# Earlier weight sums, later decay scalars, a divided split and finer waits in a hybrid decoder layer

**Profiler page.** The page is one execution under the profiler, slowest core; times in us unless marked ns, Lnnn a source line. Parts: engine busy times, 40 slices in busy tenths (PEclk is TensorE's granted clock), DMA queues, the critical chain, the costliest instruction groups (busy, mean ns, idle before and its releaser), DMA issues.

```text
span 1160.5 us, 20055 instructions
## 1 busy us (share of the span) xinstructions
PE 1115.2 (96%) x8476; PEld 971.6 (84%) x8476; DVE 777.0 (67%) x925; ACT 445.6 (38%) x597; POOL 441.3 (38%) x286
## 2 busy tenths in 40 slices
PE   6979999999999999999999999999979999999996
PEld 5879899988998887878887766888879899989985
DVE  5998379946977576543445277646897379937963
ACT  6443144423434434311123366524443234414432
POOL 0463068505733000313101188613363169406812
PEclk9989999999999999999899899999989999999998
DMA  6243223333322231122102101032223233332321
GB/s 220 73 121 127 88 92 94 119 100 105 100 82 95 104 102 45 38 79 107 37 12 64 36 3 35 4 98 84 73 87 131 73 110 108 110 109 74 101 82 73
DMA packets 33438, 98.45 MB, mean 85 GB/s; under 512 B 3536, under 2 KB 8144, under 8 KB 31696
## 3 DMA queue, kind: packets, MB, share of 16 engines
q1 hardware_dynamic: 33072, 97.26, 25.7%
q10 hardware_dynamic: 288, 0.08, 0.0%
HBM read 95.24 MB, written 2.10 MB: 84 GB/s over the span
## 4 chain that ended last, share of the span: by engine, by line
PE 89%; DVE 6%; ACT 2%; issue 1%; POOL 1%; DMA 0%; DVEq 0%; POOLq 0%; ACTq 0%
PE bank L581 25%; PE bank L583 24%; PE bank L582 24%; PE bank L1967 3%; PE bank L1734 2%; PE bank L1765 2%; PE bank L1750 1%; DVE c_sb L1029 1%; DVE w_lo L973 1%; PE bank L2025 1%; DVE cv L1478 1%; PE bank L2021 1%; PE bank L2019 1%; PE bank L2014 1%; PE bank L1392 1%
## 5 line engine op out<-in xcount | busy, mean ns | idle before, releaser
L581 PE MATMUL bank<-hb_hi,w_hi 128*128 128x256 f32 x1064 | 299.1, 281 | 16.2 <-DVE w_lo L900 13.6
L582 PE MATMUL bank<-hb_lo,w_hi 128*128 128x256 f32 x1064 | 298.4, 280 | 0.0
L583 PE MATMUL bank<-hb_hi,w_lo 128*128 128x256 f32 x1064 | 298.3, 280 | 0.0
L581 PEld LDWEIGHTS bank<-hb_hi,w_hi 128*128 128x128 f32 x1064 | 201.7, 190 | 17.3 <-issue 7.0
L582 PEld LDWEIGHTS bank<-hb_lo,w_hi 128*128 128x128 f32 x1064 | 203.7, 191 | 0.3
L583 PEld LDWEIGHTS bank<-hb_hi,w_lo 128*128 128x128 f32 x1064 | 201.2, 189 | 0.0
L581 PE MATMUL bank<-act_hi,w_hi 128*128 128x512 f32 x448 | 178.9, 399 | 10.0 <-DVE w_lo L913 10.0
L582 PE MATMUL bank<-act_lo,w_hi 128*128 128x512 f32 x448 | 178.2, 398 | 0.0
L583 PE MATMUL bank<-act_hi,w_lo 128*128 128x512 f32 x448 | 178.1, 398 | 0.0
L894 ACT ACTIVATE w_hi<-raw 128x1536 fp32r<-128x1536 f32 (+1 forms) x67 | 108.7, 1623 | 178.8 <-PE bank L583 178.8
L900 DVE TENSOR_TENSOR w_lo<-raw,w_hi 128x1536 fp32r<-128x1536 f32 (+1 forms) x67 | 158.1, 2360 | 16.0 <-ACT w_hi L894 15.3
(11 more groups left out here) (296 smaller groups left out, 1716.6 us busy)
## 6 DMA issues: line engine op xcount, KB each, us to landing
raw<-in_gate_up SPq DMA_DIRECT2D x43, 1024.0 KB, 5.4
raw<-in_w_in SPq DMA_DIRECT2D x13, 1024.0 KB, 4.9
raw<-in_down SPq DMA_DIRECT2D x8, 1024.0 KB, 5.2
raw<-in_down SPq DMA_DIRECT2D x16, 512.0 KB, 4.2
raw<-in_down SPq DMA_DIRECT2D x8, 768.0 KB, 4.2
raw<-in_w SPq DMA_DIRECT2D x8, 512.0 KB, 4.3
x<-in_x SPq DMA_DIRECT2D x4, 512.0 KB, 7.3
raw<-in_w_out SPq DMA_DIRECT2D x4, 512.0 KB, 4.7
```

What stands on the lines that cost most here:

```text
L581: pe.matmul(out_ap, wh, xh, start=first, stop=False)
L582: pe.matmul(out_ap, wh, xl, start=False, stop=False)
L583: return pe.matmul(out_ap, wl, xh, start=False, stop=last)
```

**Timings so far.**

- time, median of 3 runs: 1152.88 us (1151.11 to 1153.15)
- profiled execution, own time: 1162.3 us
- its span in the profile: 1160.5 us
- PE busy: 1115.2 us (96%)
- DVE busy: 777.0 us (67%)
- ACT busy: 445.6 us (38%)
- POOL busy: 441.3 us (38%)
- chain that ended last: PE 89%, DVE 6%, ACT 2%

**Task.**

```python
def swiglu(x, w_gate, w_up, w_down):
    return (jax.nn.silu(x @ w_gate) * (x @ w_up)) @ w_down

def gated_delta_chunked(q, k, v, g, beta):      # one of the two head groups, chunks of 64
    ...
    g = jnp.cumsum(g..., axis=-1)               # decay within a chunk
    decay = jnp.where(tril, jnp.exp(jnp.where(tril, diff, 0.0)), 0.0)
    lower = jnp.where(strict, jnp.einsum('bhnid,bhnjd->bhnij', kb, k) * decay, 0.0)
    t_mat = lax.linalg.triangular_solve(eye + lower, eye, ...)
    ...

x = x + 0.5 * swiglu(rmsnorm(x, ffn1_norm), w_gate, w_up, w_down)
y = rmsnorm(x, mix_norm) @ w_in                 # q, k, v, z, a, b and the attention's parts
...                                             # causal conv + silu on q, k, v; attention
x = x + jnp.concatenate([o_gdn, o_nsa], axis=-1) @ w_out
x = x + 0.5 * swiglu(rmsnorm(x, ffn2_norm), ...)
```

**Patch.**

1. GpSimd makes the sums of the second seven-product step (`FFN[f][PLAIN + 1]`) with `pool_first_sums` as well: three of the four sums come before the wait for the plain step ahead of it. The wait for five split activation blocks is dropped.
2. VectorE's `dve_scalars` moves from after step 5's convolutions to after step 6's evictions; the chunk sums (the first half of `dve_scalars_end`) move ahead of the last convolution.
3. The split of the first output weights is made in four pieces of 512 columns in slots 23 to 26.
4. The recurrence's first job no longer waits for all twelve convolved tiles: the later jobs wait for four, eight and twelve of them.

```diff
-SPLIT_SLOT = 24
+SPLIT_SLOTS = {23: 0, 24: 1, 25: 2, 26: 3}
...
+        def early_done(st):
+            return 8 * st.f + 4 * (1 + FFN[st.f].index(st) - PLAIN)
...
         def pool_first_sums(pool, st):
             pool.wait_ge(raw_landed[par], 16 * (st.step // 2 + 1))
             pool.tensor_tensor(S[1], A[3], A[2], ALU.add).then_inc(s_early, 1)
             pool.tensor_tensor(S[2], A[1], A[3], ALU.subtract).then_inc(s_early, 1)
-            pool.wait_ge(s_early, 4 * st.f + 1)
+            pool.wait_ge(s_early, early_done(st) - 3)
             pool.tensor_tensor(S[1], S[1], A[1], ALU.subtract).then_inc(s_early, 1)
-            pool.wait_ge(s_early, 4 * st.f + 3)
+            pool.wait_ge(s_early, early_done(st) - 1)
             pool.tensor_tensor(S[3], A[0], S[1], ALU.subtract).then_inc(s_early, 1)
             pool.wait_ge(step_done, splits(st.step) - 1)
-            pool.wait_ge(s_early, 4 * st.f + 4)
+            pool.wait_ge(s_early, early_done(st))
             pool.tensor_tensor(S[0], A[3], A[2], ALU.add).then_inc(s_sum, 4)
...
         def pool_ffn(pool, f):
             pool_first_sums(pool, FFN[f][PLAIN])
-            pool.wait_ge(hb_lo_dve, 7 * f + 5)
-            for st in FFN[f][PLAIN + 1:]:
+            pool_first_sums(pool, FFN[f][PLAIN + 1])
+            for st in FFN[f][PLAIN + 2:]:
...
+                if m == FULL_STEPS - 1:
+                    dve_scalars(dve)
                 if m + 2 < FULL_STEPS:
                     dve_split(dve, MIX0 + m + 2)
...
                         t = 2 * conv_pair(m) + ab
+                        if t == CONV_EVACS - 1:
+                            dve_chunk_sums(dve)
                         dve.wait_ge(proj_evac, t + 1)
...
-                if m == 5:
-                    dve_scalars(dve)
...
-        def dve_scalars_end(dve):
+        def dve_chunk_sums(dve):
             dve.wait_ge(cum_mm, 1)
             dve.tensor_copy(gcl[:, :], banks[6][:, 288:320]).then_inc(gcl_ready, 1)
...
+        def dve_scalars_end(dve):
             dve.wait_ge(tiny_dve, 9)
...
+        def act_out_piece(act, piece):
+            par, c = OUT0 % RING, slice(piece * SEQ, (piece + 1) * SEQ)
+            if piece == 0:
+                act.wait_ge(job_done, NJ)
+                act.wait_ge(wout_landed[0], 128)
+                act.wait_ge(raw_landed[par], 16 * (OUT0 // RING + 1))
+                act.wait_ge(step_done, splits(OUT0) - 1)
+            act.activation(w_hi[:, par, c], raw[:, par, c], ACT.Copy).then_inc(hi_ready if piece == 3 else piece_hi, 1)
+
+        def dve_out_piece(dve, piece):
+            par, c = OUT0 % RING, slice(piece * SEQ, (piece + 1) * SEQ)
+            dve.wait_ge(*((hi_ready, splits(OUT0) + 1) if piece == 3 else (piece_hi, piece + 1)))
+            dve.tensor_tensor(w_lo[:, par, c], raw[:, par, c], w_hi[:, par, c].bitcast(F32),
+                              ALU.subtract).then_inc(lo_ready if piece == 3 else piece_lo, 1)
...
-            if i == SPLIT_SLOT:
-                act.wait_ge(job_done, NJ)
-                act.wait_ge(wout_landed[0], 128)
-                act_split(act, OUT0)
+            if i in SPLIT_SLOTS:
+                act_out_piece(act, SPLIT_SLOTS[i])
...
-            if i == SPLIT_SLOT:
-                dve_split(dve, OUT0)
+            if i in SPLIT_SLOTS:
+                dve_out_piece(dve, SPLIT_SLOTS[i])
...
             if name == "g_arg" and p == 0:
-                pe.wait_ge(kqv_ready, 12)
                 pe.wait_ge(gcl_ready, 1)
                 pe.wait_ge(compact_ready, 2)
...
+            elif name == "kk" and p == 0:
+                pe.wait_ge(kqv_ready, 4)
+            elif name == "kq" and p == 0:
+                pe.wait_ge(kqv_ready, 8)
...
+                if name == "v_tok" and tt == 0 and h == 0:
+                    pe.wait_ge(kqv_ready, 12)
...
                 pe.wait_ge(lo_ready, splits(OUT0 + o) + 1)
+                if o == 0:
+                    pe.wait_ge(piece_lo, 3)
```

More of the change, by code:

```diff
@@ L473, in build @@
         sq_summed = sem("sq_summed")
+        piece_hi = sem("piece_hi")
+        piece_lo = sem("piece_lo")
         last_half = sem("last_half")
@@ L955, in act_split_sum @@
             if st is FFN[st.f][PLAIN] and half:
-                act.wait_ge(s_early, 4 * st.f + 4)
+                act.wait_ge(s_early, early_done(st))
             else:
@@ L969, in dve_split_sums @@
             if st is FFN[st.f][PLAIN] and half:
-                dve.wait_ge(s_early, 4 * st.f + 4)
+                dve.wait_ge(s_early, early_done(st))
             else:
```

**Outcome.** Run time went down by 0.57%.

| | before | after |
|---|---|---|
| time, median of 8 runs each | 1154.58 us (1148.95 to 1166.42) | 1147.12 us (1145.25 to 1148.77) |
| ratio, 95% interval | | 0.9943 (0.9924 to 0.9962) |
| profiled execution: own time, span | 1162.3, 1160.5 us | 1146.84, 1145.0 us |
| PE busy | 1115.2 us (96%) | 1105.0 us (97%) |

The change makes the kernel faster by 0.57%, which is 6.6 us of 1154.58 (0.38 to 0.76%).

A forecast was written before the change was run, and what follows sets the result against it. TensorE was taken to set the time, busy for 1115 of 1160 us, so only its waits could be saved. Gains of 2 + 0.5 + 2 = 4.5 us gave 1148.4 us, between 1142.5 and 1153.0.

The forecast's parts named there:

- Feed-forward starts: Fifth seven-product step of each feed-forward: early sums cut TensorE's 6.8 us wait; gain 1 us each, 2 us in all.
- the count of what comes and what goes: In each feed-forward, 2.6 us of idling and one collision go, three collisions of about 1.0 us come: gain 1 us.
- End of the projection: At the input projection's end a 2.9 us wait vanishes but mostly reappears at the recurrence's fourth job: gain 0.5 us.
- Attention: In attention, quarter pieces of about 0.6 us replace the undivided split, for which TensorE waits 2.6 us: gain 2 us.

**Why the prediction was right in its total, and which steps missed.**

The main cause of the gain is the early sums: GpSimd now adds the weight blocks for a feed-forward's second seven-product step before VectorE's work for that step begins. With them alone the kernel took 0.9929 of the time before (0.9890 to 0.9967), and with the whole change but these sums held back to their old moment it took 1.0052 (1.0023 to 1.0081). The total that was forecast, 4.5 us less, stands beside 6.6 us measured (ratio 0.9943, 4.4 to 8.8 us), but it came about by a term that was too small, one that was about right, and one that didn't show. That it lies so near is in part luck: the first feed-forward had more collisions than were counted, and more was gained behind them than was counted.

- Feed-forward starts, forecast 1 us each. The mechanism was right: VectorE and GpSimd hinder each other, and the early sums do collide. Two activation splits went from 2.36 to 4.56 us, and a wait of 3.2 us that was not there before came up at the first seven-product step. The place was misnamed: TensorE's long wait stood at the third seven-product step (168 products, two steps of 84, come before it), not at the fifth. The size was too small: about 4 us in the first feed-forward, and 0 to 3.5 us in the second.

  The step that failed is the count of what comes and what goes. It had three sums collide; in the first feed-forward all five took 2.0 to 2.9 us, where one takes 1.3 us alone, and in the second three of the five did. It took off 2.6 us of idling and one collision. But with the early sums over and GpSimd waiting for TensorE, three operations of VectorE also ran free in the first feed-forward, two splits of weight sums for the second seven-product step and the gating between them: 1.21 us each, where they had taken 2.2 to 2.3 us.

  The sum also had no term for the clock: behind the wait of 6.75 us TensorE ran at half its clock (granted 0.50 in the next 4 us), and behind the wait of 1.94 us that replaced it at the whole clock, which is worth about 2 us. This gain is not sure to come: with the early sums alone the granted clock was 0.50 for 4 us and more behind the new wait of 3.2 us, and with the whole change it stayed at 1.00 behind a wait of the same length.

  In the second feed-forward the collisions stayed (2.3 us an operation in the trace of the whole change) and a wait of 5.4 us was left, so the gain was smaller.
- The rule on the port. The Trainium skill, SBUF — State Buffer, section "Who interferes with whom", has it that a VectorE instruction with two SBUF inputs contends with a GpSimd instruction that reads SBUF, and that one with at most one SBUF input, outside VectorE's two-port modes, doesn't. This case's traces agree: subtractions and products of two SBUF tensors took 1.21 us alone and 2.2 to 2.3 us beside sums, while two evictions from PSUM took 1.27 to 1.28 us with and without a sum beside them.
- End of the projection, forecast 0.5 us. The reason given was right: the eviction's wait of 2.9 us went, and TensorE then waited 3.2 and 0.6 us in the recurrence for banks that VectorE empties. The gain didn't show: that part alone measured 1.0007 (0.9980 to 1.0034), which is too wide for 0.5 us, and the step behind the forecast failed in the trace. VectorE's chain was to move up by an eviction of 1.2 us less chunk sums of 0.5 us. It did not: from the projection's last squares to the operation that empties the bank it took 29.3 us before and after. The last convolution's first operation now ran beside a GpSimd operation and took 1.29 us where it had taken 0.48 us, and that used up what was left.
- Attention, forecast 2 us. About right: the four pieces of the split of the first output weights took VectorE 0.69 us each, TensorE's wait fell from 2.6 to 0.6 us, and with the divided split alone the stretch of attention and output projection shortened from 137.6 to 135.8 us. The times of that kernel, 1.0007 (0.9975 to 1.0039), are too wide to show 2 us.

What stays open: the pace of the 256-column products, 0.1133 or 0.1178 us from one to the next, worth about 7 us over a feed-forward. It came in both sizes in kernels with and without the change. For most of a feed-forward the longer one held only in three kernels without the early sums, but hardly in the one with these sums held back; whether the shorter waits favour the shorter pace, or chance did in seven traces, was not settled. It can hold a part of the measured 0.57%; the main cause it is not, since the kernel with the sums held back ran mostly at the shorter pace and still took 370.8 us for its first feed-forward, against 364.8 us with the whole change.

**What to carry to other kernels.**

Move an engine's work out of the time in which another engine that excludes it is on the critical path, even if it then collides somewhere earlier: a collision costs only what goes beyond the slack at its place, and what is free later can be more than the one wait that the profile names (here a new wait of 3.2 us against one of 6.75 us that fell to 1.94 us). Before counting a wait on the busiest engine as gained, follow what the next job on it needs: at the recurrence it was a chain on two other engines, and the wait came back a few jobs later. And long waits of TensorE can cost more than their length: add the work that the trace shows at half its clock behind them (here about 2 us behind 6.75 us).

**What the runs showed of the hardware.**

- TensorE issues the same products at two paces at the same granted clock: 0.1178 or 0.1133 us for 128x256 with a weight load for each. A pace could hold for hundreds of products; it changed at a wait, where half clock ended, or from one step of the kernel to the next; the products of 512 columns kept one pace, about 0.233 us.
- VectorE and GpSimd don't always alternate: in the first feed-forward after the change VectorE ran three operations in a row at 1.21 us while a sum of GpSimd took 4.67 us (1.3 us alone); in the second feed-forward of the same execution they slowed each other, VectorE's operations to 2.3 us and GpSimd's to 2.2 us. What decides it wasn't tried.
- A wait of about 3 us at the same place of the same kernel code was followed by TensorE at half its clock in one trace (the early sums alone, 3.16 us, granted 0.50 from 54 to 58 us) and by the whole clock in another (the whole change, 3.17 us, granted 1.00 there).
